# A new order of VectorE's and ScalarE's work in the up part of two feed-forwards

## The diff under test

In each feed-forward ScalarE copies the second block before it applies the activation of the pair before, and makes the high parts of the sums before the first part of the scaling. The copy of the first block moves ahead of the third part of the scaling, and the last part moves behind the high parts of the next weights. On VectorE the gate product moves behind the three sums of the next pair, their low part moves behind the reading of the first outer block, the fourth sum behind the reading of the last one, and the gated sums behind that.

```diff
--- before.py
+++ after.py
@@ -1245,12 +1245,12 @@
             for p in range(1, FT):
                 if p >= 2:
                     high_s4(p)
+                    copy_u2(p)
                     activate(p - 1)
-                    copy_u2(p)
-                    scale_modulation(p, 0)
                     if p < LAST:
                         high_sums(p + 1)
                         high_12(p + 1)
+                        scale_modulation(p, 0)
                     else:
                         high_step(0)
                         high_step(1)
@@ -1258,12 +1258,12 @@
                     scale_modulation(p, 2)
                 if p < LAST:
                     high_s3(p + 1)
+                    copy_s1(p + 1)
                     scale_modulation(p, 4)
-                    copy_s1(p + 1)
-                    scale_modulation(p, 6)
                     if p + 2 < FT:
                         high_11(p + 2)
                     high_22(p + 1)
+                    scale_modulation(p, 6)
 
             high_step(2)
             high_step(3)
@@ -1525,21 +1525,23 @@
                     read_c12(p - 1)
                     convolve(p - 1)
                     low_s4(p)
-                    gate_out(p - 1)
-                    if p % 2 == 0:
-                        gated_sums(p - 1)
                 if p - 2 in ada_chunks:
                     take(ada_chunks[p - 2])
                 if p < LAST:
                     make_s1_s2_s4(p + 1)
-                    low_s1_s2(p + 1)
+                if p >= 2:
+                    gate_out(p - 1)
                 read_c11(p)
                 if p < LAST:
-                    make_s3(p + 1)
+                    low_s1_s2(p + 1)
                 else:
                     low_step(0)
                     low_step(1)
                 read_c22(p)
+                if p < LAST:
+                    make_s3(p + 1)
+                if p % 2 == 0:
+                    gated_sums(p - 1)
                 if p < LAST:
                     low_s3(p + 1)
                 if p in ada_chunks:
```

## What the kernel has to compute

```python
# first block
a, b = jnp.split(h @ w_up, 2, axis=-1)
ac = conv_b + sum(conv_w[i] * a_pad[:, i:i + S] for i in range(CONV_W))
y = (jax.nn.gelu(ac) * b) @ w_down
# second block
ada = c_act @ w_ada + b_ada          # 1024 -> 6 x 1024, modulates the second block
ffn = (jax.nn.silu(h @ ffn_w_gate) * (h @ ffn_w_up)) @ ffn_w_down
```

## Baseline

| Stretch (us from the span's start) | TensorE busy, matmuls | VectorE busy | granted clock |
|---|---|---|---|
| 1340 to 1400, first up part | 56.49, 244 | 48.68 | 0.98 |
| 1520 to 1580, first up part | 52.88, 233 | 47.31 | 0.97 |
| 1640 to 1700, first up part | 53.43, 227 | 46.95 | 0.94 |
| 3100 to 3160, second up part | 60.00, 266 | 33.34 | 1.00 |
| 3220 to 3280, second up part | 60.00, 267 | 33.21 | 1.00 |

### One profiled run, no edit

One profiled execution on the slowest core, in us unless ns is written; L12 is line 12 of the kernel. 1 busy time (PEld: TensorE's weight loads), 2 busy tenths in 40 slices (PEclk: granted clock), 3 DMA queues, 4 the chain that ended last, 5 costly groups with the idle time before them and its releaser, 6 DMA issues. The chain is left out here.

```text
span 3539.8 us, 56253 instructions
## 1 busy us (share of the span) xinstructions
PE 3276.4 (93%) x22604; PEld 2718.0 (77%) x22604; DVE 2003.6 (57%) x3154; ACT 1215.9 (34%) x2048; POOL 890.2 (25%) x502
## 2 busy tenths in 40 slices
PE   8999999988999988999899899978888979999999
PEld 7888888867887767777788777758776768888887
DVE  5852656523876457777778535134333355555685
ACT  3112222122665134444345420234332143333443
POOL 2333333345111422222200144222221322222000
PEclk9999999999999989999999899979998989999999
DMA  4354334333002324444374264310010313333742
GB/s 128 134 183 126 120 108 124 115 113 122 9 9 72 122 66 140 147 137 160 125 270 121 85 186 110 111 71 21 21 39 2 125 60 100 114 100 95 265 134 93
DMA packets 355295, 387.95 MB, mean 110 GB/s; under 512 B 27328, under 2 KB 258291, under 8 KB 353835
## 3 DMA queue, kind: packets, MB, share of 16 engines
q1 hardware_dynamic: 325214, 295.50, 27.4%
q10 hardware_dynamic: 28864, 86.66, 6.5%
q0 software_dynamic: 960, 2.21, 0.3%
HBM read 271.98 MB, written 112.33 MB: 109 GB/s over the span
## 5 line engine op out<-in xcount | busy, mean ns | idle before, releaser
L951 PE MATMUL bk<-ffn_bhi,ffn_ahi 128*128 128x512 f32 x1240 | 492.5, 401 | 68.5 <-ACT ffn_u L1161 32.2
L951 PE MATMUL bk<-ffn_blo,ffn_ahi 128*128 128x512 f32 x1240 | 487.0, 397 | 0.0
L951 PE MATMUL bk<-ffn_bhi,ffn_alo 128*128 128x512 f32 x1240 | 486.8, 397 | 0.0
L914 POOL TENSOR_TENSOR ffn_alo<-ffn_raw,ffn_ahi 128x512 fp32r<-128x512 f32 x134 | 219.7, 1650 | 724.1 <-ACT ffn_ahi L1092 724.1
L211 PE MATMUL acc<-h_hi,whi 128*128 128x512 f32 x1136 | 374.4, 409 | 29.7 <-POOL wlo L171 10.9
L211 PE MATMUL acc<-h_lo,whi 128*128 128x512 f32 x1136 | 359.9, 396 | 0.0
L211 PE MATMUL acc<-h_hi,wlo 128*128 128x512 f32 x1136 | 358.2, 395 | 0.0
L194 POOL TENSOR_TENSOR whi<-raw,ones 128x1024 fp32r<-128x1024 f32 (+1 forms) x83 | 156.5, 1886 | 769.5 <-PE acc L211 564.8
L951 PEld LDWEIGHTS bk<-ffn_bhi,ffn_ahi 128*128 128x128 f32 x1240 | 238.6, 193 | 128.1 <-issue 74.2
L951 PEld LDWEIGHTS bk<-ffn_bhi,ffn_alo 128*128 128x128 f32 x1240 | 238.4, 192 | 51.0
L951 PEld LDWEIGHTS bk<-ffn_blo,ffn_ahi 128*128 128x128 f32 x1240 | 239.4, 193 | 49.3
(11 more groups left out here) (603 smaller groups left out, 6485.2 us busy)
## 6 DMA issues: line engine op xcount, KB each, us to landing
ffn_graw<-ffn_gated SPq DMA_DIRECT2D x154, 256.0 KB, 2.7
raw<-w_in SPq DMA_DIRECT2D x51, 512.0 KB, 4.0
projT<-proj_stage ACTq DMA_DIRECT2D x51, 512.0 KB, 3.0
ffn_ada_raw<-w_ada SPq DMA_DIRECT2D x12, 2048.0 KB, 9.0
ffn_raw<-w_up SPq DMA_DIRECT2D x44, 512.0 KB, 6.8
ffn_gated<-ffn_gout SPq DMA_DIRECT2D x44, 512.0 KB, 3.3
ffn_gated<-ffn_gt SPq DMA_DIRECT2D x22, 768.0 KB, 6.3
ffn_drow<-w_down SPq DMA_DIRECT2D x44, 256.0 KB, 5.6
```

The costliest lines, as they stand in the source:

```text
L914: nc.gpsimd.tensor_tensor(a_lo[:, slot], source, a_hi[:, slot], ALU.subtract).then_inc(s[f"low{slot}"], 1)
L951: ins = nc.tensor.matmul(o, wt[:, w, k, :], xt[:, x, k, :], start=first and i == 0, stop=last and i == 2, skip_group_check=reopened)
```

## On the chip

Run time went up by 1.8%.

The changed kernel takes 3601.90 us in the median of four runs (3598.65 to 3606.82), against 3538.94 us of the kernel before in the same runs: a ratio of 1.0185, with a 95% interval of 1.0167 to 1.0204. The profiled execution has a span of 3601.9 us.

A forecast was written before the change was run, and what follows sets the result against it. TensorE was taken to set the pace: about 100 us idle plus 15 to 20 of clock, against 50 before, made the first feed-forward 60 to 70 worse, the second 10 more; forecast 3600 us, range 3545 to 3640.

The forecast's parts named there:

- this chain: Late gated sums delay stores and next weights; VectorE's weighing then ends 15 us into the next pair, holding up TensorE.
- 60 to 70 us for the first feed-forward: First feed-forward: about 100 us idle and 15 to 20 of clock, against 50 before, so 60 to 70 worse.
- 10 for the second: Second feed-forward: ten pairs of 1 us each, 10 us more loss.
- 12 us of wait at each of six pairs: First feed-forward: the late weighing, ahead of all else VectorE owes, costs an estimated 12 us at each of six pairs.
- 25 of smaller waits: First feed-forward: 25 us of smaller waits beside six times 12, about 100 us idle together.
- the weights land 7 us into the next pair: Weights queued behind the gated sums' stores land at 26 us, 7 us into the next pair.
- 15 to 20 us lost to the clock: First feed-forward: 15 to 20 us of clock loss after the change, beside about 100 us idle.
- about 10 of the copy's 32 us remain as gain: First feed-forward: ending the second block's copy waits leaves perhaps 10 of 32 us, since the next wait stands behind.
- waits of 2 to 4 us: With VectorE late, the gate product freeing the first bank runs after the three sums: an estimated 2 to 4 us.

The follow-up runs named there:

- run 13: No follow-up run: in "had run 13 us before it", "run" is a verb and 13 us a time, for the scaling's third part.

## Review

### Why the prediction was right, and where its terms were off

**The cause.** The change lost its time because it made the gated sums late, and the sync engine's queue held the next weight loads behind the stores that wait for those sums. In the first up part ScalarE's waits for weights rose from 19.7 to 102.3 us, and TensorE's waits for ScalarE's copy of the second block, which the change was to end, from 32.2 to 55.3. With the loads put ahead of those stores, and nothing else altered, the changed kernel took 3494.18 us in place of 3601.90, which is 1.26% faster than before the change (ratio 0.9874, interval 0.9847 to 0.9900). The same edit on the kernel before changed nothing (3536.42 against 3537.61 us). The prediction named this chain: gated sums, stores, weights, the last part of the scaling, VectorE's weighing, the second block's copy, TensorE.

**The total.** It forecast 3600 us in a range of 3545 to 3640, and 3601.90 was measured. That it came within 2 us is luck. Its terms, 60 to 70 us for the first feed-forward and 10 for the second, were each off, in opposite directions, and added to the 3535.69 us that were known they give 3606 to 3616 and not 3600. The range and the way it would go rest on the mechanism, which held.

**The first feed-forward was put too high.** Forecast were 60 to 70 us of loss; its up part lost 37 us by the start of the first down product. The prediction had 12 us of wait at each of six pairs, 72 in all, and 25 of smaller waits. Six long waits for the copy did come, of 7.35 to 9.28 us, 48.9 together; with the short wait for the gate product right behind each they make 57. Some 20 us of smaller waits came beside them, so 77 us of idle time where about 100 had been forecast; before the change it was 43. The term that was too high is the 12 us, and the prediction's own times gave less. It had the weights land 7 us into the next pair, the weighing end at 15, and the copy due at 8. In one such pair, followed in the trace of the changed kernel, these were 8.2 and 15.6 us, with TensorE standing from 8.5 to 17.0: after the weighing there were only a reading of 0.68 us and the copy of 0.60 to come, so some 8.5 us, not 12. The links were placed rightly: with the last part of the scaling put back ahead of the weights, the up part ended 43 us earlier and the whole took 3553.12 us. With the gated sums alone moved forward in VectorE's turn, to directly behind the gate product, it took 3555.27 us. Both cut the same chain; the two together were not run.

**The clock was a small part of it, as forecast.** The prediction had 15 to 20 us lost to the clock in the first feed-forward, against some 13 before, so 2 to 7 more. Over its whole up part, with 1956 matmuls started in either kernel, TensorE was busy for 456.17 us before and for 459.39 after, 3 us more; the other 34 of the 37 us are idle time.

**The second feed-forward was put too low.** Forecast were ten pairs of 1 us; its up part lost 23 us. TensorE's waits in it, after the change, from 3000 to 3400 us:

```profile
PE bk L951 <- ACT ffn_u L1161: 9.2, 8, 2.3
PE bk L951 <- DVE ffn_gout L1407: 8.0, 7, 1.2
```

The prediction counted the late copy, which is about right at 1.2 us each, but not the gate product, which costs as much again. It stands in VectorE's turn behind a low part whose high part ScalarE makes only after the late weights; VectorE waited 63.9 us for that high part, in 8 waits. ScalarE's waits for weights rose from 21.0 to 107.1 us in this up part. Over the whole up part, with 1860 matmuls before and 1861 after, TensorE was busy for 429.31 and 434.38 us, so 5 of the 23 us are clock and 18 idle time. With the gated sums moved forward this up part was 3.9 us longer than before the change, and with the loads ahead of the stores 4.2 shorter.

**What the orders are worth by themselves was put much too low.** The prediction let about 10 of the copy's 32 us remain as gain. On kernels that both load the weights ahead of the stores, the new orders are worth 42 us, from 3536.42 to 3494.18 (the kernel before took 3537.61 and 3539.94 us beside them). There the copy's waits are gone altogether, the gate product, for which the prediction had waits of 2 to 4 us, costs 12.9 us in twelve waits of at most 2.0, and from 1340 to 1760 us the granted clock stays at 1.00. In the first up part, 36 us shorter so, TensorE's idle time fell from 43.5 to 21.3 us and its busy time, for the same matmuls, from 454.57 to 440.91: some 14 of the 36 us come from the clock.

**The copy's move needs the others.** It looked like the useful part, and alone it made the kernel before slower, 3569.75 us. The activation then waits for TensorE's second product too, VectorE stands up to 5.6 us at the gate product with the sums of the next pair behind it, and the third block's copy comes late: 53.2 us of waits in 28. With the whole change and the loads ahead, where the three sums go before the gate product, VectorE waited for the activation once between 3000 and 3400 us, for 5.6 us, against 78.3 us in 17 waits with the copy alone moved. So the parts of the change can't be priced one by one.

**The turns are kept strictly.** ScalarE stood 11.06 us for the weights while the last part of the scaling waited behind them; its data had landed, since the third part, which uses the same load, had run 13 us before it. The Trainium skill, "TensorE: Matmul & The Clock Gate", section "Architectural detail: the array is 16× 32×32, not 1× 128×128", says that the queues of ScalarE and VectorE are strictly first in, first out. The trace agrees with those 11.06 us.

### What to carry to other kernels

When an operation is moved later in an engine's turn, follow what its result releases on the other queues, and above all in a queue that issues transfers: a store that waits there holds every load behind it, here for a product that TensorE needed a pair later. Before such a move, put the loads that depend on nothing late ahead of the stores that do; by itself that brought nothing here, and it turned a loss of 63 us into a gain of 45. An operation moved ahead of another also hands its own wait to it, as the copy did to the activation.

### What was not expected of the hardware

After 8.55 us without work TensorE started its matmuls 0.43 us apart for some 3 us, and then 0.23 us apart, in the changed kernel's timeline:

```profile
1422.13 0.63 PE L951 MATMUL bk<-ffn_blo,ffn_ahi 128*128 128x512 f32 x1
...
1422.56 0.63 PE L951 MATMUL bk<-ffn_bhi,ffn_alo 128*128 128x512 f32 x1
...
1425.25 0.39 PE L951 MATMUL bk<-ffn_bhi,ffn_ahi 128*128 128x512 f32 x1
...
1425.48 0.39 PE L951 MATMUL bk<-ffn_blo,ffn_ahi 128*128 128x512 f32 x1
```

The granted clock was 0.50 from 1421.55 to 1424.60, the lower of its two levels (1.2 GHz), and 1.00 from 1425.00 on, the upper (2.4 GHz). After the wait of 1.75 us in the same pair the first two were 0.31 us apart and the next ones 0.23 us. After a wait of 2.06 us before the change they were 0.23 us apart for 1.3 us, then 0.43 us for some 3 us, at a granted clock of 0.50. A longer wait didn't always bring this: in the kernel before one of 3.27 us, until 1756.91, was followed by 1.00. In the changed kernel with the weight loads ahead of the stores, with twelve waits of at most 2.0 us, the granted clock stayed at 1.00 in every stretch of 60 us from 1340 to 1760; before the change, with waits of up to 3.9 us, it fell to 0.94 in some.

The Trainium skill, "TensorE: Matmul & The Clock Gate", section "Wait — 56ns, not 53.3ns?", gives 426.7 ns from start to start for 512 columns at the lower level and 215.7 ns at the upper. The trace agrees at the lower, and shows 0.226 us at the upper (1060 matmuls in 240 us without a gap), 5% more, in matmuls that each have a weight load.
